# Gathered rows take the open slot that was filled longest ago, in place of a list of slots walked in turn

## The chip, the cores and the metric

The kernel runs on one core of one Trainium2 chip. The metric is the device time of one execution in microseconds: a median over several executions, and for the rows of a trace the time of one profiled execution. Everything is float32.

## What is computed

Two layers of a hybrid trunk run over 128 prompt tokens and 512 sample tokens. Each layer has three mixers (gated delta rule, retention, gated linear attention), a gated merge, and then a layer of retrieved experts, which is what this change is about:

```
def block(xb):                                   # xb: 128 tokens x 1024
    qry = (xb @ wq).reshape(128, 8, 2, 64)
    s = einsum('prsk,snk->prsn', qry, subkeys)   # two scores per head, 128 keys each
    s1, i1 = top_k(s[:, :, 0], 16); s2, i2 = top_k(s[:, :, 1], 16)
    top_s, top_pos = top_k(all 256 sums s1 + s2, 16)
    idx = rows of the tables for the 16 best pairs
    gate = softmax(top_s)
    u = take(u_tab, idx); act = gelu(einsum('prkd,pd->prk', u, xb))
    v = take(v_tab, idx)
    return einsum('prk,prkd->pd', gate * act, v)
```

So each of the 128 tokens of a block has 8 heads of 16 rows, taken from a first table (peer_u, for the dots) and again from a second one (peer_v, for the sum). A row has 1024 numbers, 4 KB. There are 5 blocks: the prompt block (e = 0) and four sample blocks (e = 1 to 4).

## The kernel before

One gather fetches one row for each of the 128 tokens of a block: 128 x 1024 numbers, 512 KB, by an indirect DMA that GpSimd issues (`gather`, L2662). A layer has 5 blocks x 128 rows x 2 tables, so 1280 gathers; 1024 of them belong to the four sample blocks and go out in one fixed order, the list STREAM (L827 to L833).

STREAM has 33 *periods* (n = 0 to 32), one per head of the four blocks and one more. In period n the gathers alternate: a first-table row of head n, a second-table row of head n - 1, sixteen of each (period 0 has only the first, period 32 only the second). Block e's heads are periods 8(e - 1) to 8(e - 1) + 7, so the blocks change in periods 8, 16 and 24. There the first-table rows already belong to the new block while the second-table rows still belong to the old one.

What becomes of a gathered row: VectorE multiplies a first-table row with the block's tokens and sums (`dot`, L2118 to L2121, one instruction of 128 x 1024 and a read of its sum). The 16 dots of a head become 16 coefficients (ScalarE's gelu, then a product on VectorE after the third dot of the next period). A second-table row is then multiplied and summed by TensorE with two matmuls against a diagonal of its coefficients (`add_pe_row`, L1375); in block 1 four rows of 16 are summed by VectorE in place of that (`add_dve_row`, L2097).

Between its dots VectorE does other work in a written order (`head_of_dots`, L2559): the routing of the head after the next, parts of the merge of sample group B (periods 0 to 6), and from period 7 on, one step per dot, a generator of three parts: the finish of the prompt block (`finish(0)`), the residual and layer norm of group B, the finish of block 1. In periods 17 and 25 it finishes blocks 2 and 3.

A gathered row lies in a *slot* of 4 KB per partition. There are 24, made from tiles that are idle for the time: the three states (ST0 to ST2), mod_row (MROW), parts of the arena (U0 to U3, XTRA, LOW, MIXED, GAP), eight pieces of the weight slab, and four of hT. Which gather takes which slot is worked out when the program is built: each block has a list of slots and walks it in turn with a counter of its own (`turn_of`).

```
        RINGS[1] = [ST0, ST1, ST2, MROW, U3, XTRA, U2, LOW, MIXED]
        RINGS[2] = RINGS[1] + [GAP, U0, U1]
        RINGS[3] = RINGS[4] = SHARED + RINGS[2]
```

So block 1 has 9 slots, block 2 has 12, blocks 3 and 4 have 24 (SHARED is the slab and hT). Before a gather is issued, GpSimd waits until the row that held its slot before has been used (`need_slot`, L2651): dot_done for a first-table row, rows_added (TensorE) or axpy_done (VectorE) for a second-table one. GpSimd has one queue: while it waits, every later gather waits behind.

SyncE issues all other loads from one queue too. The norm rows of the experts' finish (`load_norm(l, 1, "E", ...)`, L637) are loaded ahead of the stream. Once the merge of group B is over, SyncE loads the prompt block's tokens and its modulation (`load_expert_block(l, 0)`), then group B's residual, norm rows and modulation.

Of the kernel before, what the change touches and what calls it, by code (L numbers as in the profile page):

```python
# [20 lines left out]
P = 128  # L21
D = 1024
# [133 lines left out]
def trunk_program(nc, A, plan, debug=None):  # L156
    ctx = ExitStack()
    with ctx:
# [128 lines left out]
        resid = {g: Stage(f"resid{g}", csem, plan) for g in GRP}  # L287
        peq = {g: Stage(f"peq{g}", csem, plan) for g in GRP}
# [163 lines left out]
        MASK_AT = 11264  # L452

        @block.sync
        def _(sp):
# [93 lines left out]
            for l in range(DEPTH):  # L549
# [87 lines left out]
                load_norm(l, 1, "E", ln_e_loaded)  # L637
# [7 lines left out]
                load_expert_block(l, 0)  # L645
                load_residual(l, "B")
# [21 lines left out]


        def bank(i, s):  # L670

            return ps[i % 2][:, 0:SET_TOKENS[s]]


        def norm_bank(c, s):

            return ps[6 + c % 2][:, 0:SET_TOKENS[s]]

        def block_no(n, d, s):

            return n if d == 0 else (len(SET_BLOCKS[s]) - 1) - n

        def block_cols(n, d, s):
            b = block_no(n, d, s)
            return slice(b * P, (b + 1) * P)

        def block_of(tile, n, d, s):

            return tile[:, block_no(n, d, s), :]

        def halves(tile, lv, side):

            return tile.rearrange("p h (m a s) -> p (h m) a s", a=2, s=1 << lv)[:, :, side, :]

        def halves4(tile, lv, side):
            return tile.rearrange("p h (m a s) -> p h m a s", a=2, s=1 << lv)[:, :, :, side, :]

        def nodes(tile, lv):
            return tile.rearrange("p h (m t) -> p h m t", t=2 << lv)

        def tiles(names, at):
            out = {}
            for x in names:
                out[x] = view(at, H, P)
                at += MW
            return out, at


        DN = {"raw": view(W0, 2, 520), "conv": view(W0 + 1040, 2, 512), "sq": view(W0 + 2064, 2, TS),
              "rn": view(W0 + 3088, 2, TS), "vT": view(W0 + 4112, H, TS)}  # L710

        DNU = []
        at = W0
        for d in DIRS:
            u, at = tiles(("rep", "brep", "kst", "eGR", "GRm", "NLT", "AT", "X", "XT", "Y", "vb"), at)
            u |= {"kbe": u["rep"], "khat": u["brep"], "qg": u["eGR"], "DT": u["GRm"], "vn": u["X"], "nwT": u["Y"],
                  "ps": ps[4 * d:4 * d + 4]}
            DNU.append(u)
        for x, n in (("g", 32), ("beta", 32), ("adt", 32), ("sp", 32), ("gcs", 96), ("gc", 32), ("eg", 32), ("eG", 32),
                     ("kdec", 32), ("bEg", 32)):  # L720
            DN[x] = arena[:, at:at + n]
            at += n
        PEER_AT = 19968
        assert at <= PEER_AT

        def dn_of(x, s):

            return DN[x][:, 0:8 * len(SET_BLOCKS[s])]

        def dn_by_block(x, s):  # L730

            return dn_of(x, s).rearrange("p (b c) -> p b c", c=8)

        def dn_scalar(x, n, d, s):
# [8 lines left out]
        RT = {"DT": arena[:, W0:W0 + 1024].rearrange("p (d h t) -> p d h t", d=2, h=H),
              "qdec": arena[:, W0 + 1024:W0 + 2048].rearrange("p (d h t) -> p d h t", d=2, h=H), "rs": view(W0 + 2048, 2, TS)}
        RTU = []
        at = W0 + 3072
        for parity in (0, 1):
            RTU.append([])
            for d in DIRS:
                u, at = tiles(("kst", "AT", "khat", "qg"), at)  # L750
                u["ps"] = ps[4 * d:4 * d + 4]
                RTU[parity].append(u)
        assert at <= PEER_AT

        HG = {"q": view(0, H, TS), "G": view(W0, 2 * H, TS), "k": view(W0 + 4096, 2 * H, TS),
              "l1": view(2048, 2, TS), "l2": view(3072, 2, TS)}
        HGU = []
        spare = [2048 + MW * i for i in range(4)] + [16384 + MW * i for i in range(6)]
        for d in DIRS:
            u = {x: view(spare.pop(0), H, P) for x in ("kst", "AT", "eG", "GD", "aux")}  # L760
            u |= {"khat": u["kst"], "qg": u["eG"], "khT": u["GD"], "ps": ps[4 * d:4 * d + 4], "eGt": small[:, 300 + 4 * d:304 + 4 * d]}
            HGU.append(u)

        def hg_pairs(l, s, d):

            return slab_at(l, ("hi", s))[:, 4 * d:4 * d + 4, :].rearrange("p a (h t) -> p a h t", h=H)
        PK = {"acc": view(7168, 2, D), "sc": arena[:, 9216:11264]}
        at = 11264
        for x, n in (("keys", 2 * N_KEYS), ("cand", TOPK * TOPK), ("tv", 2 * TOPK), ("tif", 2 * TOPK), ("fv", TOPK), ("pi", TOPK),
# [2052 lines left out]
```

## Time and profile before

| | us |
|---|---|
| median of 3 runs | 6565.69 (6556.29 to 6578.79) |
| the profiled execution, its own time | 6563.04 |
| span of its trace | 6561.2 |

The 1.84 us between the profiled execution's time and its span lie around the span. The trace gives for each engine the time in which it was busy, for each idle time what ended it, and for a stretch the busy time of each engine, the clock that TensorE was granted, the mean busy share of the 16 DMA engines and the bytes that they moved per second. The share can be a little over 1. "issue" as the end of an idle time means that the engine waited for nothing that the profile shows.

### The profile page before, as it was taken

The numbers are of one execution on the slowest core, as the hardware profiler recorded it, in microseconds if no ns is written. First come the engines' busy times: TensorE is split into PE (matmuls) and PEld (weight loads), VectorE is DVE, ScalarE is ACT, GpSimd is POOL, SyncE is SP. The second block draws the span as 40 slices with busy tenths as digits, with TensorE's granted clock in tenths as the row PEclk, the third lists the DMA queues.
The fourth block names the chain that finished last, engine by engine and source line by source line (L and its number), as shares of the span: only waits on it lengthen the run. The fifth ranks groups of instructions, "written<-read, shape, count | busy, mean of one in ns | idle before, by whom it ended". The sixth has DMA issues, their size and how long they took to land. (4 is left out here: it accounts for less than half of the span.)

```text
span 6561.2 us, 58070 instructions
## 1 busy us (share of the span) xinstructions
PE 5071.0 (77%) x19711; PEld 3042.7 (46%) x19711; DVE 4014.9 (61%) x8527; ACT 1523.9 (23%) x3062; POOL 3085.8 (47%) x2860
## 2 busy tenths in 40 slices
PE   6788998878677686765767799988868768767476
PEld 4665954446543242222347759456644424223122
DVE  3237767657766665654633377678676667667363
ACT  4415312310111111111144153124111112111011
POOL 0010134237566676755720101343656757767375
PEclk8999999989898898987989999998988979989698
DMA  4372166359899898977952611661989989989597
GB/s 161 136 250 82 40 218 207 126 208 368 327 355 359 330 387 331 404 300 289 413 222 103 214 60 50 220 231 39 362 310 353 352 336 369 380 343 411 185 403 318
DMA packets 559875, 1731.14 MB, mean 264 GB/s; under 512 B 49114, under 2 KB 61552, under 8 KB 559400
## 3 DMA queue, kind: packets, MB, share of 16 engines
q0 software_dynamic: 368640, 1342.34, 54.0%
q1 hardware_dynamic: 190942, 385.09, 16.2%
q8 instruction: 160, 2.62, 0.2%
q14 instruction: 133, 1.09, 0.0%
HBM read 1713.52 MB, written 16.35 MB: 264 GB/s over the span
## 5 line engine op out<-in xcount | busy, mean ns | idle before, releaser
L2121 DVE CUSTOM_DVE_ANT_0 arena<-arena 128x1024 f32<-128x1024 f32 x682 | 833.8, 1226 | 523.9 <-DMA arena<-in_peer_u,peer_idxs 522.6
L1375 PE MATMUL ps<-arena 128*128 128x512 f32 x1736 | 889.8, 654 | 332.8 <-DMA arena<-in_peer_v,peer_idxs 187.1
L2665 POOL DMA_INDIRECT arena<-in_peer_u,peer_idxs x682 | 729.5, 1070 | 575.4 <-DVE arena L2121 288.5
L2665 POOL DMA_INDIRECT arena<-in_peer_v,peer_idxs x598 | 688.6, 1152 | 346.0 <-issue 139.3
L1375 PEld LDWEIGHTS ps<-arena 128*128 128x128 f32 x1736 | 342.2, 208 | 856.6 <-issue 724.5
L927 PE MATMUL ps<-hT,slab 128*128 128x512 f32 (+1 forms) x2048 | 590.0, 450 | 24.3 <-DVE arena L2414 14.2
L2121 DVE CUSTOM_DVE_ANT_0 states<-states,arena 128x1024 f32<-128x1024 f32 x298 | 365.7, 1227 | 337.0 <-DMA states<-in_peer_u,peer_idxs 335.7
L1775 ACT ACTIVATE arena<-consts,arena 128x128 f32<-128x128 f32 x960 | 330.0, 393 | 991.8 <-PE ps L1375 560.0
L1375 PE MATMUL ps<-states,arena 128*128 128x512 f32 x632 | 363.3, 708 | 216.5 <-DMA states<-in_peer_v,peer_idxs 159.2
L1286 PE MATMUL ps<-hT,slab 128*128 128x256 f32 (+1 forms) x2304 | 453.0, 351 | 43.3 <-ACT arena L1724 22.2
L1375 PE MATMUL ps<-slab,arena 128*128 128x512 f32 x704 | 360.8, 659 | 154.3 <-ACT arena L1775 83.7
L2665 POOL DMA_INDIRECT states<-in_peer_v,peer_idxs x308 | 360.1, 1169 | 231.9 <-DVE arena L2121 121.1
L927 PEld LDWEIGHTS ps<-hT,slab 128*128 128x128 f32 x2048 | 329.6, 203 | 277.2 <-issue 258.7
L1286 PEld LDWEIGHTS ps<-hT,slab 128*128 128x128 f32 x2304 | 390.6, 195 | 101.5 <-ACT arena L1724 23.0
L2665 POOL DMA_INDIRECT states<-in_peer_u,peer_idxs x298 | 321.4, 1078 | 181.0 <-issue 75.9
L2691 POOL TENSOR_TENSOR arena<-arena,consts 128x512 f32<-128x512 f32 x20 | 26.7, 1348 | 803.8 <-DVE arena L2282 803.6
L2732 POOL TENSOR_TENSOR slab<-slab,arena 128x256 f32<-128x256 f32 x140 | 153.0, 1118 | 447.8 <-ACT slab L1700 447.8
L2121 DVE CUSTOM_DVE_ANT_0 slab<-slab,arena 128x1024 f32<-128x1024 f32 x176 | 215.6, 1225 | 212.6 <-DMA slab<-in_peer_u,peer_idxs 212.1
L1375 PEld LDWEIGHTS ps<-states,arena 128*128 128x128 f32 x632 | 130.6, 220 | 421.8 <-issue 369.8
L1375 PEld LDWEIGHTS ps<-slab,arena 128*128 128x128 f32 x704 | 140.7, 209 | 368.7 <-issue 276.6
L1375 PE MATMUL ps<-mod_row,arena 128*128 128x512 f32 x416 | 217.2, 647 | 71.6 <-DMA mod_row<-in_peer_v,peer_idxs 71.5
L1375 PE MATMUL ps<-hT,arena 128*128 128x512 f32 x352 | 193.6, 692 | 98.2 <-DMA hT<-in_peer_v,peer_idxs 50.2
(320 smaller groups left out, 9085.0 us busy)
## 6 DMA issues: line engine op xcount, KB each, us to landing
slab<-in_w_in SPq DMA_DIRECT2D x88, 2048.0 KB, 9.4
slab<-in_ada_w SPq DMA_DIRECT2D x23, 2048.0 KB, 7.9
arena<-in_w_branch SPq DMA_DIRECT2D x36, 1024.0 KB, 21.2
slab<-in_w_out SPq DMA_DIRECT2D x12, 2048.0 KB, 18.0
slab<-in_peer_wq SPq DMA_DIRECT2D x12, 2048.0 KB, 13.9
arena<-mod_scratch SPq DMA_DIRECT2D x30, 512.0 KB, 12.2
arena<-in_peer_u,peer_idxs POOLq DMA_INDIRECT x682, 6.3
arena<-in_peer_v,peer_idxs POOLq DMA_INDIRECT x598, 6.4
```

Of the source, the lines that this page charges most:

```text
L927: last = mm(bank(i0 + c, s), wt[:, k, c * P:(c + 1) * P], hT[:, k, 0:tn], start=(k == 0), stop=(k == KC - 1))
L1286: last = mm(ps[i % 2][:, 0:tn], slab_at(l, ("merge", g, m, hf))[:, k, c * P:(c + 1) * P], hT[:, k, t0:t0 + tn], start=(k == 0), stop=(k == ...
L1375: last = mm(ps[ACC_BANKS[e][half]][:, :], diag[(added(e, j) - 1) % DIAGS], row(e, 1, j)[:, 512 * half:512 * half + 512], start=(j == PE_RO ...
L1775: fn(diag[(added(e, j) - 1) % DIAGS], C["ident"], ACT.Copy, scale=PK["coef"][:, j:j + 1]).then_inc(diag_ready, 1)
L2121: v.tensor_tensor_reduce(out=row(e, 0, j), in0=row(e, 0, j), in1=h_block(e), scale=1.0, scalar=0.0, op0=ALU.mult, op1=ALU.add, accum_out=p ...
L2665: g_.indirect_dma_start(out=row(e, table, j), out_offset=None, in_=(u_rows, v_rows)[table], in_offset=bass.IndirectOffsetOnAxis(ap=PKU["id ...
L2691: dn.pool.mark(g_.tensor_tensor(U["GRm"], U["GRm"], bc_mid(C[f"neg{d}"], H), ALU.add), ("GRm", d, n))
L2732: hg.pool.mark(g_.tensor_tensor(x, x, halves4(HG["k"][:, H * d:H * d + H, block_cols(n, d, s)], lv, d), ALU.mult), ("XK", lv, d, n))
```

## The change

It has four parts.

1. The slot of a gather of STREAM is the one filled longest ago among the slots that are *open* in its period. OPEN says when a slot is open. In periods 0 to 5 there are 14 open slots, in 6 to 8 ten, in 9 and 10 twelve, in 11 to 15 fourteen, from 16 on twenty-two. The four pieces of hT are no longer slots; four pieces of the arena are new: LN0 and LN1 (where the norm rows of the experts' finish lie), open up to period 5, and BT0 and BT1 (where group B's modulation lies), open up to period 5 and again from 11 on. The prompt block's gathers keep their lists.
2. The norm rows of the experts' finish are loaded later: behind the prompt block's loads, after a wait until the last rows in LN0, LN1, BT0 and BT1 have been used.
3. The sum of the prompt block's two accumulators ("two") leaves `finish(0)` and goes ahead of the first dot of the stream, since one accumulator lies in U1, which is now open from period 0 on.
4. GpSimd's other waits go to where a slot opens: "two" ahead of every use of U1, the residual of the prompt block's finish ("res") when U0 opens, the merge when GAP opens, group B's features ("h") when BT0 and BT1 open.

Two pairs of stages also share their semaphores now (resid and peq of groups P and A), and the slot table stands ahead of SyncE's program, which now reads it.

```diff
+        slabs = slab[:, :, :, :].rearrange("p a k n -> p (a k n)")
+        ring = state_slots + [mod_row[:, :, :].rearrange("p a n -> p (a n)")] + UNIT + [EXTRA]
+        ring += [arena[:, at:at + D] for at in (19456, 8192, 5120, 17408, 18432, 25600, 26624)]
+        ring += [slabs[:, at:at + D] for at in range(0, slabs.shape[1], D)]
+        ST0, ST1, ST2, MROW, U0, U1, U2, U3, XTRA, LOW, MIXED, GAP, LN0, LN1, BT0, BT1 = range(16)
+        SLABS = list(range(16, len(ring)))
+        PROMPT_RINGS = [U3, XTRA, U0, U1, ST0], [U3, XTRA, ST0, ST1, ST2, U2]
+        LAST = R_HEADS * (NB - 1)
+        OPEN = {s: [(0, LAST)] for s in range(len(ring))} | {s: [(2 * R_HEADS, LAST)] for s in SLABS}
+        OPEN |= {U0: [(9, LAST)], GAP: [(9, LAST)], LN0: [(0, 5)], LN1: [(0, 5)], BT0: [(0, 5), (11, LAST)], BT1: [(0, 5), (11, LAST)]}
...
+        for at, (n, e, table, j) in enumerate(STREAM):
+            s = min((s for s in range(len(ring)) if any(a <= n <= b for a, b in OPEN[s])), key=lambda s: (taken[s], s))
+            taken[s] = at + 1
+            for first in (a for a, b in OPEN[s] if 0 < a <= n <= b):
+                if (s, first) not in opened:
+                    opened[s, first] = (e, table, j)
+                    last_before[s] = in_slot.get(s)
+            take(s, e, table, j)
+            if n <= 5 and s in (LN0, LN1, BT0, BT1):
+                last_before[s] = (e, table, j)
...
-                load_norm(l, 1, "E", ln_e_loaded)
...
                 load_expert_block(l, 0)
+                for slot in (LN0, LN1, BT0, BT1):
+                    slot_free(sp, last_before[slot])
+                load_norm(l, 1, "E", ln_e_loaded)
                 load_residual(l, "B")
                 load_residual_mods(l, "B")
...
-        RINGS[1] = [ST0, ST1, ST2, MROW, U3, XTRA, U2, LOW, MIXED]
-        RINGS[2] = RINGS[1] + [GAP, U0, U1]
-        RINGS[3] = RINGS[4] = SHARED + RINGS[2]
...
                     if e == 0:
-                        dve.wait_ge(axpy_done, SLOTS)
-                        dk.mark(tt(acc[:, 0, :], acc[:, 0, :], acc[:, 1, :], ALU.add), "two")
-                        yield
                         w(dk, "two")
...
+                dve.wait_ge(axpy_done, SLOTS)
+                ex[0].dve.mark(tt(PP["acc"][:, 0, :], PP["acc"][:, 0, :], PP["acc"][:, 1, :], ALU.add), "two")
...
-                        if (e, j) == (2, 0):
-                            w(merge["B"].pe, ("pb", 23))
-                        if (e, j) == (2, 5):
-                            w(ex[0].dve, ("xb", "ln"))
...
+                    if slot_of[e, table, j] == U1:
+                        w(ex[0].dve, "two")
+                    opened_slot = opens.get((e, table, j))
+                    if opened_slot == U0:
+                        w(ex[0].dve, "res")
+                    if opened_slot == GAP:
+                        w(merge["B"].pe, ("pb", 23))
+                    if opened_slot in (BT0, BT1):
+                        w(resid["B"].dve, ("h", BLOCKS["B"][-1]))
                     gather(e, table, j)
```

How the order of the instructions moves is shown at two places. The first is GpSimd's queue where period 24 begins. `in_peer_u` is a first-table row, now of block 4, `in_peer_v` a second-table row, still of block 3; ahead of the arrow stands the tile that holds the slot, and behind "waits" what must have happened. Before:

```order
L2665 DMA arena<-in_peer_u,peer_idxs 128x1024 [waits dot_done]
L2665 DMA arena<-in_peer_v,peer_idxs 128x1024 [waits rows_added]
L2665 DMA slab<-in_peer_u,peer_idxs 128x1024 [waits dot_done,routed]
L2665 DMA slab<-in_peer_v,peer_idxs 128x1024 [waits dot_done]
L2665 DMA slab<-in_peer_u,peer_idxs 128x1024 [waits rows_added]
```

And now:

```order
L2686 DMA mod_row<-in_peer_v,peer_idxs 128x1024 [waits rows_added]
L2686 DMA arena<-in_peer_u,peer_idxs 128x1024 [waits dot_done]
L2686 DMA arena<-in_peer_v,peer_idxs 128x1024 [waits rows_added]
L2686 DMA arena<-in_peer_u,peer_idxs 128x1024 [waits dot_done,ex0_dve,routed]
...
L2686 DMA slab<-in_peer_u,peer_idxs 128x1024 [waits dot_done]
L2686 DMA slab<-in_peer_v,peer_idxs 128x1024 [waits rows_added]
```

Before, the rows of block 4 jump to the first slab slots, where the rows of block 3 are just then, and the second-table row in the slab waits for a dot; now first-table rows follow first-table rows in one walk through all slots, and second-table rows follow second-table rows. The second place is SyncE's queue, from the store of group A's residual (x_scratch<-arena) to the loads of group B's residual. Before:

```order
L547 DMA x_scratch<-arena 128x2x1024 [waits residA_dve,residA_act,residA_pe]
L494 DMA arena<-in_ln_g 128x1024
L494 DMA arena<-in_ln_b 128x1024
L460 DMA arena<-in_w_branch 128x4x512
...
L505 DMA arena<-x_scratch 128x1024 [waits ex1_pe,mergeB_pool,xr_P_stored,mergeB_dve,xr_A_stored,mergeB_act,mergeB_pe]
L499 DMA arena<-mod_scratch 128x1024
L535 DMA arena<-x_scratch 128x2x1024
```

And now:

```order
L747 DMA arena<-x_scratch 128x1024 [waits ex1_pe,mergeB_pool,xr_P_stored,mergeB_dve,xr_A_stored,mergeB_act,mergeB_pe]
L741 DMA arena<-mod_scratch 128x1024
L736 DMA arena<-in_ln_g 128x1024 [waits dot_done,rows_added]
L736 DMA arena<-in_ln_b 128x1024
L777 DMA arena<-x_scratch 128x2x1024
```

The two norm loads moved past all the weight loads of group B's merge, to behind the prompt block's tokens and modulation, and the first of them waits for gathered rows to have been used.

## Rows read from the trace of the kernel before

**Rows 1.** The page, busy time of each engine, share of the span, instructions.
```profile
PE 5071.0 (77%) x19711; PEld 3042.7 (46%) x19711; DVE 4014.9 (61%) x8527; ACT 1523.9 (23%) x3062; POOL 3085.8 (47%) x2860
```

**Rows 2.** Stretches of the first layer: periods 1-6, 7-8, 9, 10-15, 16, 17, 18-23, 24, 25.
```profile
core 0: us, PE busy (x) PEld busy (x) DVE busy (x) ACT busy (x) POOL busy (x), PEclk, DMA share, GB/s
...
1746.40:2076.00 329.60, 255.39 (x757) 146.76 (x755) 216.76 (x510) 53.48 (x120) 228.90 (x207) 0.91 0.95 354
2076.00:2212.80 136.80, 86.55 (x164) 34.55 (x164) 88.81 (x189) 18.52 (x39) 70.14 (x66) 0.80 0.89 338
2212.80:2258.80 46.00, 31.30 (x66) 12.59 (x67) 31.75 (x76) 10.42 (x23) 36.25 (x32) 0.85 0.97 361
2258.80:2527.60 268.80, 213.98 (x538) 101.31 (x537) 179.08 (x458) 51.57 (x129) 205.86 (x192) 0.95 0.99 379
2527.60:2591.90 64.30, 40.54 (x75) 15.63 (x73) 31.06 (x80) 9.48 (x22) 31.05 (x32) 0.81 0.72 271
2591.90:2638.60 46.70, 28.94 (x56) 11.20 (x56) 32.15 (x78) 10.01 (x21) 36.90 (x33) 0.86 0.95 344
2638.60:2884.70 246.10, 191.21 (x396) 76.39 (x396) 170.72 (x447) 45.46 (x114) 187.55 (x193) 0.92 1.02 413
2884.70:3014.60 129.90, 57.88 (x72) 19.11 (x72) 31.21 (x83) 8.88 (x21) 29.94 (x32) 0.65 0.42 137
3014.60:3060.30 45.70, 29.45 (x56) 11.35 (x56) 32.00 (x78) 10.01 (x21) 35.91 (x33) 0.85 0.96 353
```

**Rows 3.** Stretches of the second layer: periods 1-6, 7-8, 10-15, 16, 24.
```profile
4932.20:5259.10 326.90, 254.88 (x760) 147.56 (x759) 214.52 (x507) 53.37 (x120) 228.84 (x207) 0.92 0.95 354
5259.10:5399.50 140.40, 91.91 (x168) 36.34 (x166) 90.08 (x192) 18.52 (x39) 69.89 (x65) 0.76 0.89 335
...
5444.90:5719.10 274.20, 218.54 (x539) 102.96 (x540) 179.66 (x461) 51.45 (x129) 212.99 (x193) 0.93 0.99 372
5719.10:5782.80 63.70, 40.63 (x75) 15.83 (x73) 31.08 (x80) 9.48 (x22) 30.48 (x33) 0.81 0.72 274
...
6075.30:6205.10 129.80, 57.52 (x72) 19.12 (x72) 31.24 (x83) 8.88 (x21) 30.00 (x33) 0.64 0.42 137
```

**Rows 4.** Stretches of the gathers alone (L2665): us, GpSimd busy (count), clock, DMA.
```profile
1746.40:2076.00 329.60, 213.73 (x192) 0.91 0.95 354
...
2638.60:2884.70 246.10, 187.55 (x193) 0.92 1.02 413
```

**Rows 5.** The gathers of period 24: idle time before them (us, times), time to landing.
```profile
  DVE arena L2121: 87.9, 15
...
DMA to landing us min/median/max: 4.1/4.5/7.2
```

**Rows 6.** GpSimd in order of time, period 24: start, us, instruction, idle time before.
```profile
2894.64 0.94 POOL L2665 DMA_INDIRECT slab<-in_peer_u,peer_idxs  x1 [0.30 <-issue]
2901.32 0.94 POOL L2665 DMA_INDIRECT slab<-in_peer_v,peer_idxs  x1 [5.74 <-DVE arena L2121]
2902.56 0.94 POOL L2665 DMA_INDIRECT slab<-in_peer_u,peer_idxs  x1 [0.30 <-issue]
```

**Rows 7.** The gathers of periods 1 to 6: idle time before them (us, times).
```profile
  DVE arena L2097: 30.5, 14
  PE ps L1375: 20.5, 9
```

**Rows 8.** SyncE's queue in order of time, first of these loads and the last three.
```profile
2091.26 0.34 SPq L505 DMA_DIRECT2D arena<-x_scratch  x1
...
2093.99 1.68 SPq L499 DMA_DIRECT2D arena<-mod_scratch  x3
```

**Rows 9.** VectorE in order of time: the accumulators' sum, group B's first residual step.
```profile
2110.46 1.21 DVE L2528 TENSOR_TENSOR arena<-arena 128x1024 f32<-128x1024 f32 x1
...
2139.70 0.68 DVE L1947 TENSOR_TENSOR arena<-ps,arena 128x512 f32<-128x512 f32 x1
```

**Rows 10.** Line 1940, group B's features: duration ns, first and last start.
```profile
L1940 DVE TENSOR_TENSOR arena<-arena x2: 1225/1226/1226, 2240.9 to 2258.0; 128x1024 f32<-128x1024 f32 x2
```

**Rows 11.** DMA in periods 7 and 8: queue of SyncE (packets, MB, share); loads, landing.
```profile
q1 hardware_dynamic: 4235, 11.59, 22.0%
...
arena<-mod_scratch SPq DMA_DIRECT2D x5, 512.0 KB, 16.8
```

More of the change, by code:

```diff
@@ new lines, in trunk_program, with take @@
+        slot_of, held_before, times_in = {}, {}, {}
+        in_slot, filled, taken, opened, last_before = {}, [0] * len(ring), [0] * len(ring), {}, {}
+        def take(s, e, table, j):
+            slot_of[e, table, j], held_before[e, table, j] = s, in_slot.get(s)
+            in_slot[s] = (e, table, j)
+            filled[s] += 1
+            times_in[e, table, j] = filled[s]
+        for table in (0, 1):
+            for j in range(SLOTS):
+                own = PROMPT_RINGS[table]
+                take(own[j % 4 if table == 0 and j < FIRST_DOTS else j % len(own)], 0, table, j)
@@ new lines, in added, with slot_free @@
+        def added(e, j):
+            if e == 0:
+                return j + 1
+            own = PE_ROWS if on_pe(e, j) else DVE_ROWS
+            before = R_HEADS * sum(len(own[x]) for x in range(1, e)) + j // TOPK * len(own[e]) + own[e].index(j % TOPK) + 1
+            return before if on_pe(e, j) else SLOTS + before
+        def slot_free(eng, row):
+            e, table, j = row
+            if table == 0:
+                eng.wait_ge(dot_done, e * SLOTS + j + 1)
+            else:
+                eng.wait_ge(rows_added if on_pe(e, j) else axpy_done, added(e, j))
@@ new lines, in head_slots, with pair_slots, need_row, row @@
+        def head_slots(r):
+            return slice(TOPK * r, TOPK * r + TOPK)
+        def pair_slots(q):
+            return slice(2 * TOPK * q, 2 * TOPK * q + 2 * TOPK)
+        DOTS_AT = {"rtp": 44, "rt": 3, "rto": 12, "hgp": 4}
+        SUMS_AT = {"hgo": 18, "merge": 3}
+        def need_row(eng, l, e, table, j):
+            s = slot_of[e, table, j]
+            eng.wait_ge(gathered[s], l * (16 * filled[s]) + 16 * times_in[e, table, j])
+        def row(e, table, j):
+            return ring[slot_of[e, table, j]]
@@ L695, in halves4 @@
[L695 to L722, printed above, removed]
@@ L743, in trunk_program @@
[L743 to L762, printed above, removed]
@@ L2651, in need_slot @@
             def need_slot(e, table, j):
[L2653 to L2660 removed]
+                if held_before[e, table, j] is not None:
+                    slot_free(pool, held_before[e, table, j])
             def gather(e, table, j):
```

266 lines of the change are left out of this document (133 added, 133 removed).

## The prediction

> **What bounds the kernel now.** I read the page first, then the stretches of the first layer, then what GpSimd waited for in the worst stretch, then the same stretches of the second layer. Over the whole span no engine is full: TensorE is busy 77%, VectorE 61%, GpSimd 47% [rows 1]. So the bound has to be looked for stage by stage, and the stage of this change is the stream of gathers: 33 periods per layer, of 32 gathers each (16 in the first and the last), all issued by GpSimd in one fixed order. The stretches are cut where the first gather of a period starts; that 192 gathers lie in the first of them shows that it holds six periods [rows 4].
>
> The reader is to see three kinds of stretch [rows 2]. In periods 18 to 23 the transfers are the limit: DMA share 1.02, 413 GB/s, 246.1 us, so 41.0 us a period. GpSimd is full there too, with 187.55 us in 193 gathers [rows 4], 0.97 us each, and nearly all the rest is the 0.30 us between two instructions. In periods 1 to 6 the DMA share is 0.95 and the gathers are mixed with weight loads: 329.6 us, 54.9 a period. And there are holes: period 24 takes 129.9 us at a DMA share of 0.42, period 16 takes 64.3 at 0.72, periods 7 and 8 together 136.8 at 0.89. The second layer shows the same holes within 4 us [rows 3].
>
> The cause of the hole stands in GpSimd's own rows: in period 24 it sat idle 87.9 us before 15 gathers, each time until a dot of VectorE had ended [rows 5]. The order of time shows the pattern [rows 6]: gathers go out in pairs, and the second-table gather of a pair (in_peer_v) starts only 6.7 us after the first-table gather (in_peer_u) did. That gather has to land (median 4.5 us here, [rows 5]) and be summed before the next may start. The code says why. Blocks 3 and 4 share one list of slots, but each block walks it with its own counter. In period 24 the rows of block 4 begin at the list's start while the rows of block 3 still walk it from where they are, which is the same place: 16 of the 32 gathers take the slot that the gather just before them filled. Working out the table gives 4 such gathers in period 16, 4 in period 8, 16 in period 24, and none elsewhere.
>
> **The change part by part.** All sums are against the profiled execution, 6563.0 us, which is 2.7 under the median of the three runs.
>
> *Period 24.* Taking the slot filled longest ago, every gather of this period reuses a slot filled 22 gathers before. The cover for the landing is then as good as in periods 18 to 23, where the distance was 24. So 129.9 becomes 41.0: -88.9, and -88.8 in the second layer [rows 2, 3]. Ends: 41.0, and 46.7 as in period 17, which follows a hole and carries the finish of a block.
>
> *Period 16.* Eight slots are fresh and the rest 22 old, so nothing waits. Its neighbours before it, periods 10 to 15, take 268.8 / 6 = 44.8 us, and 45.7 in the second layer. I take these: -19.5 and -18.0. Ends: 41.0 and 46.7, so -23.3 to -17.6.
>
> *Periods 7 and 8.* Ten slots instead of nine, and no slot taken twice running. But the stretch also carries 11.59 MB of other loads, 22.0% of it [rows 11], so it can't shrink to steady periods. Its DMA work is 0.89 x 136.8 = 121.8 us; at the share of 0.99 that periods 10 to 15 reach, 123.0. The 1.05 MB of the norm rows are now loaded here, at 0.220 x 136.8 / 11.59 = 2.6 us per MB: 2.7. That gives 125.7, so -11.1; the second layer, 140.4 us at 0.89, gives 128.9, so -11.5. Ends: -14.7 (share 1.02) and -3.
>
> *Periods 1 to 6.* Fourteen slots instead of nine, ten from the third gather of period 6. GpSimd stood 30.5 us behind VectorE's row sums and 20.5 behind TensorE's in this stretch [rows 7], mostly at a period's start, where the first summed row needs its coefficient. With 14 slots those stalls go, but the DMA share is already 0.95. At 0.99 the stretch takes 316.3 us: -13.3, and -13.2 in the second layer. Ends: 0, and -22.6 at 1.02.
>
> *Periods 9 to 15, 17 to 23, 25 to 32.* Twelve to 14 slots instead of 12, and 22 instead of 24. I take 0. From 12 slots to 24 a period shortens by 44.8 - 41.0 = 3.8 us, so two slots fewer may cost 0.6 us in each of 15 periods, 9.5 in all, at most; and periods 17 and 25 (46.7 and 45.7) may fall to 41.0 when no hole precedes them, 10.4 less.
>
> *The sum of the two accumulators* leaves the finish of the prompt block and goes ahead of the first dot: 1.21 us [rows 9], taken away in period 7 and added in period 0. The fifth gather of period 0 waits for it, and behind that wait the whole stream is queued; before, nine gathers could go out ahead of the first dot, now four. With 14 slots the stream makes this up while VectorE works on the first rows. I take 0, with up to 4 us.
>
> *SyncE's queue.* The two norm loads (512 KB each) now stand between the prompt block's loads and those of group B's residual, behind a wait for four slots. SyncE came to this place at 2091.26 us [rows 8]. The slots' last rows belong to period 5, and that ended one period before 2076.0, at about 2021 [rows 2], so the wait is over before it begins. Behind it, group B's loads start some 1.2 us later. VectorE needs them at 2139.70 [rows 9], 44 us after the last of these loads was issued at 2095.7, and such loads land in 16.8 [rows 11]: hidden. If they came later, VectorE would stand, and all dots behind it.
>
> *GpSimd's wait for group B's features* ahead of period 11's first gather: the last of these VectorE steps starts at 2258.0 [rows 10], and period 11 begins some 45 us later (2212.8 + 46.0 + 44.8 is 2303.6). Both move together. Hidden.
>
> Sum: 88.9 + 19.5 + 11.1 + 13.3 = 132.8 in the first layer, 88.8 + 18.0 + 11.5 + 13.2 = 131.5 in the second: 264.3 us. 6563.0 - 264.3 = **6299 us**, 4.0% faster. All of it is time on the path: after the hole GpSimd issues at its smallest spacing again, so nothing is caught up later.
>
> **The rivals.**
>
> *B, the gathers refill no faster than in the mixed stretches.* Period 9 is a refill after a hole and moves 361 GB/s, 46.0 us; periods 1 to 6 move 354. If that is a ceiling for any stretch with changing work, period 24 falls to 46.0 (-83.9), period 16 to 46.0 (-18.3), periods 7 and 8 to 136.8 x 338 / 354 + 2.7 = 133.3 (-3.5), and periods 1 to 6 keep their time: 105.7 a layer, 6352 us. For it: every stretch after a hole is slow. Against it: periods 18 to 23 hold 413 GB/s for 246 us. The Trainium skill has such a limit (DMA: Bandwidth & Descriptors, section Bandwidth): some 358 GB/s of HBM per core, below the 435 of the fabric. By that rule period 24, 16.8 MB, would take an estimated 47 us; the trace's 413 GB/s speaks against it.
>
> *C, the waits are all that counts.* If the 51.0 us of waits in periods 1 to 6 go entirely, periods 7 and 8 fall to 92 (twice period 9), period 16 to 41.0, and periods 17 and 25 to 41.0: 51.0 + 44.8 + 23.3 + 88.9 + 10.4 = 218.4 a layer, 6126 us. Against it: a gather takes GpSimd 1.11 us in periods 1 to 6 (213.73 / 192) and 0.97 in the steady ones, so the transfers hold it up there as well.
>
> *D, slower.* The wait for four slots on SyncE's single queue holds group B's loads so long that VectorE stands at the residual. It decides from 2139.7 - 2095.7 - 16.8 = 27 us of delay on; each further us costs one in each layer. To end slower the hold must pass 27 + 132 = 159 us; at 180 us the kernel takes 6563 + 2 x 21 = 6605. Against it: the rows waited for were gathered 70 us before SyncE comes there.
>
> *E, no change.* Something behind the stream sets the end, or the slots collide as before. Then 6563. Against it: the slot table shows no distance under 10.
>
> **How the numbers follow.** The forecast has 0.66, B 0.20, C 0.08, D 0.03, E 0.03. The range goes from 6235 (nearly all low ends together: 88.9 + 23.3 + 14.7 + 22.6 + 10.4 = 159.9 a layer, 6243) to 6365, which takes in B and some of the costs of fewer slots. C, D and E stay outside, 0.14. About 0.3% (20 us) is what a measurement of this kernel can tell from no change. Faster: 0.66 + 0.20 + 0.08 = 0.94; same 0.03; slower 0.03.
>
> **What would show it.** Right: no period of 130 us; period 24 near 41 us at a DMA share of 1.02; period 16 near 45; GpSimd's idle time before gathers nearly all 0.30 us from period 11 on. Forecast against B: GB/s in period 24, 413 or 360. Forecast against C: periods 1 to 6 near 316 us or near 279. Wrong: VectorE standing for loads at the residual (D), or GpSimd waiting longest for anything but a dot or a row sum. The prediction fails if period 24 stays above 60 us, or if periods 18 to 32 lengthen with 22 slots by more than 10 us.

## The result and the profile after

The changed kernel takes **6215.6 us** (median of 4 runs, 6200.88 to 6221.84) against 6570.8 for the kernel before in the same series (4 runs, 6556.29 to 6578.79): a ratio of **0.9459**, 95% interval 0.9434 to 0.9483. The forecast was 6299 with a range from 6235 to 6365: the sign came, and the gains of periods 16 and 24, but the whole gain is larger than the range allowed. The profiled execution has a span of 6215.8 us, 345.4 less than before. The page's row of busy times, to be laid beside [rows 1]:

```profile
PE 4986.7 (80%) x19711; PEld 3032.5 (49%) x19711; DVE 4012.9 (65%) x8527; ACT 1524.0 (25%) x3062; POOL 3063.8 (49%) x2860
```

The work is the same (GpSimd 3063.8 us instead of 3085.8, VectorE 4012.9 instead of 4014.9, with equal counts); nearly all that has gone is waiting. TensorE's busy time fell by 84.3 us with equal counts, and its mean granted clock over the span is 0.915 instead of 0.898. Where the waiting went, the stretches show. They are cut again where the first gather of a period starts. First layer, periods 1-6, 7-8, 9, 10, 16, 18-23 and 24, with the columns of [rows 2]:

```profile
1759.00:2046.60 287.60, 241.04 (x750) 144.99 (x748) 212.27 (x505) 53.09 (x119) 226.10 (x207) 0.93 1.01 402
2046.60:2160.00 113.40, 81.62 (x157) 32.95 (x158) 81.80 (x181) 18.41 (x38) 72.25 (x65) 0.85 0.98 387
2160.00:2213.40 53.40, 35.31 (x73) 13.93 (x71) 38.11 (x86) 10.74 (x24) 36.45 (x33) 0.84 1.00 389
2213.40:2261.80 48.40, 39.08 (x111) 21.10 (x112) 36.00 (x88) 12.07 (x27) 37.43 (x32) 0.89 0.97 364
...
2483.80:2524.60 40.80, 31.55 (x68) 12.91 (x68) 28.55 (x77) 9.27 (x21) 31.04 (x33) 0.96 1.02 412
...
2570.00:2813.30 243.30, 189.71 (x392) 76.56 (x392) 169.29 (x441) 45.33 (x114) 184.73 (x193) 0.92 1.03 415
2813.30:2854.50 41.20, 31.52 (x64) 12.55 (x64) 28.67 (x77) 8.67 (x20) 31.47 (x32) 0.92 1.02 415
```

Second layer, periods 1-6, 7-8 and 24, beside [rows 3]:

```profile
4771.70:5063.60 291.90, 243.71 (x752) 144.87 (x751) 213.53 (x504) 53.47 (x120) 231.36 (x207) 0.92 1.01 397
5063.60:5179.10 115.50, 81.80 (x163) 32.57 (x162) 83.99 (x185) 18.31 (x38) 70.52 (x65) 0.86 0.98 380
...
5822.30:5862.60 40.30, 31.32 (x64) 12.38 (x64) 28.74 (x77) 8.68 (x20) 30.53 (x32) 0.92 1.03 416
```

Against the forecast, term by term, in us (first layer / second layer):

| periods | before | forecast of the change | after | measured change |
|---|---|---|---|---|
| 1-6 | 329.6 / 326.9 | -13.3 / -13.2 | 287.6 / 291.9 | -42.0 / -35.0 |
| 7-8 | 136.8 / 140.4 | -11.1 / -11.5 | 113.4 / 115.5 | -23.4 / -24.9 |
| 9-10 | 93.8 / 95.6 | 0 | 101.8 / 101.8 | +8.0 / +6.2 |
| 11-15 | 221.1 / 223.9 | 0 | 222.0 / 210.6 | +0.9 / -13.3 |
| 16 | 64.3 / 63.7 | -19.5 / -18.0 | 40.8 / 41.1 | -23.5 / -22.6 |
| 24 | 129.9 / 129.8 | -88.9 / -88.8 | 41.2 / 40.3 | -88.7 / -89.5 |
| all 33 | 1605.8 / 1608.9 | -132.8 / -131.5 | 1434.4 / 1427.6 | -171.4 / -181.3 |

The stream fell by 352.7 us in all and the span by 345.4. The difference lies ahead of the first layer's stream, which begins at 1730.5 us instead of 1719.9; over the profiles of the experiments it begins between 1719.1 and 1735.3, so this is not put down to the change.

Period 24 is the forecast's own number. In GpSimd's order of time, the rows that answer to [rows 6], every gather is now 0.30 us behind the one before it, where a second-table gather stood 5.74 us for a dot:

```profile
2823.43 1.88 POOL L2686 DMA_INDIRECT slab<-in_peer_u,peer_idxs  x1 [0.31 <-issue]
2825.62 0.94 POOL L2686 DMA_INDIRECT slab<-in_peer_v,peer_idxs  x1 [0.30 <-issue]
2826.86 0.94 POOL L2686 DMA_INDIRECT slab<-in_peer_u,peer_idxs  x1 [0.31 <-issue]
```

The whole loss and gain can be read from one view: what GpSimd waited for before the gathers, over the whole stream of the first layer (us, times). Before:

```profile
  DVE arena L2121: 137.9, 24
  PE ps L1375: 65.9, 111
  DVE arena L2097: 44.6, 18
  DVE arena L2140: 1.6, 1
  DVEq L2049: 1.1, 1
```

After (L2148 is the dot, L1402 and L2124 are the row sums of TensorE and VectorE, L2647 is the sum "two"):

```profile
  PE ps L1402: 31.2, 54
  DVE arena L2124: 22.3, 9
  DVE arena L2647: 3.3, 1
  DVE arena L2167: 3.3, 3
  DVE arena L2148: 0.4, 1
  DVE small L1936: 0.3, 1
```

Each time holds the 0.30 us between two gathers, so the part that is waiting is 251.1 - 155 x 0.30 = 204.6 us before and 60.8 - 69 x 0.30 = 40.1 after: 164.5 less, of the 171.4 by which this layer's stream became shorter. Waits for dots are gone, 137.9 to 0.4; of the waits for row sums about half is left.

### The profile page after: what moved, and what is told of

The parts are those of the page before. It is cut to its first block and busy times, and to the rows that moved or that the text cites. A ratio compares the mean times of both kernels' runs of the same rounds, so it can differ in the third digit from the quotient of the medians.

```text
span 6215.8 us, 58182 instructions
## 1 busy us (share of the span) xinstructions
PE 4986.7 (80%) x19711; PEld 3032.5 (49%) x19711; DVE 4012.9 (65%) x8527; ACT 1524.0 (25%) x3062; POOL 3063.8 (49%) x2860
## 5 line engine op out<-in xcount | busy, mean ns | idle before, releaser
L1402 PE MATMUL ps<-arena 128*128 128x512 f32 x2152 | 1070.3, 641 | 288.4 <-DMA arena<-in_peer_v,peer_idxs 149.8
L2148 DVE CUSTOM_DVE_ANT_0 arena<-arena 128x1024 f32<-128x1024 f32 x794 | 970.0, 1225 | 500.5 <-DMA arena<-in_peer_u,peer_idxs 498.5
L2686 POOL DMA_INDIRECT arena<-in_peer_u,peer_idxs x794 | 863.6, 1088 | 554.4 <-DVE arena L2148 288.5
L2686 POOL DMA_INDIRECT arena<-in_peer_v,peer_idxs x710 | 774.9, 1091 | 414.0 <-issue 178.2
L1402 PEld LDWEIGHTS ps<-arena 128*128 128x128 f32 x2152 | 420.5, 204 | 905.5 <-issue 755.3
L2148 DVE CUSTOM_DVE_ANT_0 states<-states,arena 128x1024 f32<-128x1024 f32 x294 | 359.6, 1224 | 233.0 <-DMA states<-in_peer_u,peer_idxs 231.1
L1402 PE MATMUL ps<-slab,arena 128*128 128x512 f32 x776 | 379.8, 632 | 104.4 <-ACT arena L1802 61.1
L2686 POOL DMA_INDIRECT states<-in_peer_v,peer_idxs x252 | 299.0, 1186 | 120.7 <-issue 56.4
L1402 PE MATMUL ps<-mod_row,arena 128*128 128x512 f32 x456 | 246.1, 666 | 111.6 <-ACT arena L1802 59.9
L2148 DVE CUSTOM_DVE_ANT_0 slab<-slab,arena 128x1024 f32<-128x1024 f32 x190 | 232.6, 1224 | 154.4 <-DMA slab<-in_peer_u,peer_idxs 153.9
L1402 PE MATMUL ps<-states,arena 128*128 128x512 f32 x456 | 243.8, 663 | 103.1 <-DMA states<-in_peer_v,peer_idxs 50.1
L1402 PEld LDWEIGHTS ps<-slab,arena 128*128 128x128 f32 x776 | 149.0, 201 | 331.5 <-issue 276.2
L974 PE MATMUL ps<-hT,slab 128*128 128x128 f32 (+1 forms) x768 | 220.8, 449 | 36.0 <-issue 23.6
L1321 PE MATMUL ps<-arena 128*128 128x256 f32 (+1 forms) x1152 | 235.2, 348 | 9.1 <-DVE arena L2547 4.8
```

What stands on the lines that cost most here:

```text
L974: last = mm(bank(h, s), wt[:, k, h * P:(h + 1) * P], hT[:, k, 0:tn], start=(k == 0), stop=(k == KC - 1))
L1321: last = mm(ps[2 + i % 2][:, 0:tn], slab_at(l, ("branch", g, m, hf))[:, k, c * P:(c + 1) * P], BT[g][:, m * H + k, :], start=(k == 0), sto ...
L1402: last = mm(ps[ACC_BANKS[e][half]][:, :], diag[(added(e, j) - 1) % DIAGS], row(e, 1, j)[:, 512 * half:512 * half + 512], start=(j == PE_RO ...
L2148: v.tensor_tensor_reduce(out=row(e, 0, j), in0=row(e, 0, j), in1=h_block(e), scale=1.0, scalar=0.0, op0=ALU.mult, op1=ALU.add, accum_out=p ...
L2686: g_.indirect_dma_start(out=row(e, table, j), out_offset=None, in_=(u_rows, v_rows)[table], in_offset=bass.IndirectOffsetOnAxis(ap=PKU["id ...
```

## The experiments

The theories: IN FLIGHT (with more slots more gathers are on their way at once, and GpSimd's waits, not the DMA's busy share, say what a stretch can lose), against several in which the busy share is the used part of a limit, or in which the even spacing of the slots does it, or VectorE's other work, or the bytes. The series of runs of before that stand beside them have medians of 6570.2, 6566.1 and 6570.8 us.

**1. The counter alone.** The kernel before, with blocks 3 and 4 walking their common list by one counter.

```diff
-            key = ("P", table) if e == 0 else e
+            key = ("P", table) if e == 0 else min(e, 3)
```

> The kernel before, with one edit: blocks 3 and 4 walk their common list of 24 slots with one counter, so no gather of period 24 takes the slot of the gather before it. All else as before. If the hole of period 24 is time on the path and only that double walk makes it, period 24 falls from 129.9 us to 41 (40 to 46), every other period keeps its time within 2 us, and the kernel takes 2 x 89 = 178 us less, about 6393. If what the hole holds back is caught up later, or something else bounds the end, less than 100 us are gained and periods 25 to 32 lengthen.

6386.0 us (6376.8 to 6403.31), ratio 0.9715 [0.9698, 0.9731]. Period 24 takes 41.1 and 40.8 us at 409 and 411 GB/s, and periods 7-8 (138.6 and 140.4) and 16 (65.1 and 64.3) stay as they were. So one line, the colliding counter, is half of the gain, and it lies on the path whole: the median falls by 184.2 us where the two periods lose 177.8. One part of the expectation missed in the profiled run, the slowest of the four: periods 26-32 of the second layer took 278.8 us instead of 263.2. GpSimd waited for no slot there beyond its 0.30 us; its own gathers took 215.8 us instead of 200.1, the kind of longer gathers that the last section describes, and in the first layer the same periods kept their time (265.1 against 265.4).

**2. The rule with the old number of slots.** The changed kernel with 9, 12 and 20 open slots, and the norm loads at their old place.

```diff
-        OPEN |= {U0: [(9, LAST)], GAP: [(9, LAST)], LN0: [(0, 5)], LN1: [(0, 5)], BT0: [(0, 5), (11, LAST)], BT1: [(0, 5), (11, LAST)]}
+        OPEN |= {U0: [(9, LAST)], U1: [(9, LAST)], GAP: [(9, LAST)], LN0: [], LN1: [], BT0: [], BT1: []}
...
+                load_norm(l, 1, "E", ln_e_loaded)
...
-                for slot in (LN0, LN1, BT0, BT1):
-                    slot_free(sp, last_before[slot])
-                load_norm(l, 1, "E", ln_e_loaded)
```

> The changed kernel with its rule, but without the new slots: 9 open in periods 0 to 8, 12 in 9 to 15, 20 from 16 on; norm rows loaded early, as before. Theory IN FLIGHT (the number of open slots sets what a stretch moves): periods 1 to 6 go back to 330 and 327 us in the two layers, periods 7 and 8 together stay under 122, 16 and 24 stay near 41; in all some 6216 + 2 x 45 = 6306. Rival RULE (the order of reuse and the moved waits and loads made the gain, not the number of slots): periods 1 to 6 stay under 300 us and the kernel within 15 us of 6216.

6299.58 us (6295.24 to 6312.4), ratio 0.9586 [0.957, 0.9602]. Its stretches of periods 1-6 and 7-8, first layer:

```profile
1754.20:2084.90 330.70, 259.36 (x770) 150.93 (x769) 217.15 (x513) 53.48 (x120) 234.66 (x208) 0.91 0.95 351
2084.90:2200.90 116.00, 81.86 (x164) 32.95 (x162) 83.07 (x181) 18.41 (x38) 68.26 (x66) 0.88 0.96 366
```

The rule closes the three changes of block (7-8 to 116.0 and 118.6, 16 to 45.6 and 40.9, 24 to 40.4 and 40.1), and periods 1-6 stay at 330.7 and 329.8: what they lost in the changed kernel comes from the slots. In medians the counter is worth 184 us, the rest of the rule with the old number of slots 86 more, and the slots the last 84.

**3. Ten slots, and 4. twelve slots in periods 0 to 5.** As experiment 2, but with U1 open from the start as in the change, BT0 and BT1 from period 11 on (ten slots) or also in 0 to 5 (twelve); the norm loads again early.

```diff
-        OPEN |= {U0: [(9, LAST)], GAP: [(9, LAST)], LN0: [(0, 5)], LN1: [(0, 5)], BT0: [(0, 5), (11, LAST)], BT1: [(0, 5), (11, LAST)]}
+        OPEN |= {U0: [(9, LAST)], GAP: [(9, LAST)], LN0: [], LN1: [], BT0: [(11, LAST)], BT1: [(11, LAST)]}
...
+        OPEN |= {U0: [(9, LAST)], GAP: [(9, LAST)], LN0: [], LN1: [], BT0: [(0, 5), (11, LAST)], BT1: [(0, 5), (11, LAST)]}
```

> The changed kernel with 10 open slots in periods 0 to 8 (U1 added to the nine, LN0, LN1, BT0 and BT1 closed there), norm rows loaded early; from period 9 on as in the changed kernel. Ten slots give an even distance: first-table rows follow first-table rows. IN FLIGHT: one slot more than nine takes about a fifth of the 42 us that five slots took off periods 1 to 6: 315 to 325 us there, kernel near 6216 + 2 x 32 = 6280. Rival EVEN (a first-table row need no longer wait for a summed row, and that is the gain): periods 1 to 6 at 285 to 300 us, kernel near 6225.

> The changed kernel with 12 open slots in periods 0 to 5 (LN0 and LN1 closed, BT0 and BT1 open) and ten in 6 to 8, norm rows loaded early; from 9 on as in the changed kernel. IN FLIGHT: periods 1 to 6 lie between ten slots (316 us) and fourteen (288 to 292), near 302; kernel near 6235. If two more slots beyond 12 gain nothing there, 288 to 293 us and 6216.

6250.75 us (6242.81 to 6261.99), ratio 0.9514 [0.9498, 0.953], with ten; 6224.66 us (6221.65 to 6229.11), ratio 0.9481 [0.9465, 0.9497], with twelve. Periods 1-6 of the first layer with ten slots:

```profile
1763.90:2079.70 315.80, 245.96 (x746) 144.07 (x746) 216.03 (x502) 52.97 (x119) 231.32 (x208) 0.93 0.97 365
```

And with twelve:

```profile
1753.30:2054.30 301.00, 245.79 (x746) 145.06 (x745) 215.02 (x502) 53.08 (x119) 228.90 (x207) 0.91 0.99 383
```

With experiment 2 and the changed kernel these make four rows (waits: GpSimd's idle time behind row sums and dots in the stretch; landing: median from issue to landing; first layer but for the second number):

| slots | periods 1-6, us | DMA share | GB/s | waits | landing |
|---|---|---|---|---|---|
| 9 | 330.7 / 329.8 | 0.95 | 351 | 48.4 | 6.2 |
| 10 | 315.8 / 316.3 | 0.97 | 365 | 32.0 | 6.5 |
| 12 | 301.0 / 299.4 | 0.99 | 383 | 13.9 | 8.7 |
| 14 | 287.6 / 291.9 | 1.01 | 402 | 6.8 | 9.3 |

From 9 slots to 14 the time falls by 43.1 us and the waits by 41.6, which holds for IN FLIGHT. TensorE's granted clock does not make it: it was 0.91 with 9 slots and with 12, which lie 29.7 us apart. The rival EVEN falls at ten slots, where it had 285 to 300 us. But the step from nine to ten is one slot and brings 14.9 us, the other two steps are two slots each and bring 14.8 and 13.4. With nine slots a first-table row takes the slot of a second-table row, with ten one of its own table's; part of the first step may come from that, and no run here tells the two apart. In the stair of experiment 5 nine slots lie evenly between eight and ten. Ten slots came out some 30 us below the total expected of it.

**5. A stair of slots in the steady stretch.** The changed kernel with 14 open slots in periods 19-20, 12 in 21-22, 10 in 23-24, 9 in 26-27 and 8 in 28-29, where hardly any other load runs (1.02 MB in 26-27). One profiled run, 6300.74 us.

```diff
+        OPEN |= {s: [(2 * R_HEADS, 18), (25, 25), (30, LAST)] for s in SLABS}
+        OPEN |= {s: [(9, 20), (25, 25), (30, LAST)] for s in (U0, GAP)}
+        OPEN |= {s: [(0, 22), (25, 25), (30, LAST)] for s in (LOW, MIXED)}
+        OPEN |= {XTRA: [(0, 25), (30, LAST)], U3: [(0, 27), (30, LAST)]}
```

> The changed kernel with slots closed in steps in the steady periods, where hardly any other load runs: 14 open in periods 19 and 20, 12 in 21 and 22, 10 in 23 and 24, all 22 in 25, 9 in 26 and 27, 8 in 28 and 29, 22 from 30 on. It measures what the DMA share says of the room that is left. IN FLIGHT: fewer slots move fewer bytes while the share falls much less: 415 GB/s at share 1.02 with 22, at 10 slots some 350 GB/s with a share still over 0.92, at 8 slots 300 GB/s over 0.85; the busy time per MB grows from 2.47 us to 2.7 and more. Rival SHARE (the step that the prediction took: the share is the part of the limit that is used): share and GB/s fall together, so that GB/s divided by the share stays at 405 within 2% on every step.

Its five steps in the first layer, two periods each:

```profile
2608.00:2690.30 82.30, 65.30 (x135) 26.18 (x133) 58.06 (x150) 15.14 (x38) 62.79 (x64) 0.92 1.03 416
2690.30:2777.50 87.20, 62.94 (x132) 24.91 (x132) 56.94 (x150) 15.03 (x38) 65.79 (x64) 0.92 1.00 388
2777.50:2867.20 89.70, 64.36 (x127) 24.82 (x128) 55.86 (x149) 14.55 (x37) 64.31 (x64) 0.90 0.98 369
2911.50:3009.90 98.40, 67.69 (x128) 24.64 (x127) 57.27 (x152) 14.54 (x37) 69.23 (x64) 0.90 0.94 353
3009.90:3108.80 98.90, 65.57 (x129) 24.21 (x128) 57.03 (x149) 14.55 (x37) 68.42 (x64) 0.91 0.91 339
```

Read the last two columns: from 14 slots to 8 the rate falls by 19% (416 to 339) and the share by 12% (1.03 to 0.91). If the share were the used part of a limit, 339 GB/s would stand at 0.84. Nine slots give 0.94 at 353 without any weight load, which is the 0.95 at 354 of periods 1-6 before [rows 2]: that pair of numbers is the mark of nine slots, not of the mixed work. Fourteen slots carry as much as 22 do (415). The fall is smaller than IN FLIGHT had expected (350 at ten slots, 300 at eight).

**6. Two slots earlier.** U0 and GAP open from period 8 on, so period 8 has twelve slots in place of ten.

```diff
-        OPEN |= {U0: [(9, LAST)], GAP: [(9, LAST)], LN0: [(0, 5)], LN1: [(0, 5)], BT0: [(0, 5), (11, LAST)], BT1: [(0, 5), (11, LAST)]}
+        OPEN |= {U0: [(8, LAST)], GAP: [(8, LAST)], LN0: [(0, 5)], LN1: [(0, 5)], BT0: [(0, 5), (11, LAST)], BT1: [(0, 5), (11, LAST)]}
```

> The changed kernel with U0 and GAP open from period 8 on in place of 9, so twelve slots there in place of ten. It asks what holds periods 7 to 10, which take 58, 55, 53 and 48 us against 41 in the steady ones. If it is the slots (IN FLIGHT): period 8 falls by 4 to 7 us in each layer, kernel near 6205. If it is VectorE's chain of the residual and finish steps between its dots (BUSY VECTORE): period 8 stays within 2 us of 55.5 and the kernel within 5 us of 6216.

6204.13 us (6191.88 to 6208.25), ratio 0.9452 [0.9437, 0.9468], not to be told from the changed kernel. Period 8 falls from 55.4 and 56.0 us to 50.6 and 49.2, and period 9 grows from 53.3 and 53.5 to 55.6 and 56.3: about half of what one period wins the next gives back. Period 8 did what IN FLIGHT expected, but over periods 7 to 10 only 1.0 and 2.7 us are left of it.

**7. More slots from period 11 on, and 8. no more than 14.** Experiment 7 is experiment 6 with four further pieces of the arena from period 11 and the slab from 13; experiment 8 is the changed kernel without slab slots.

```diff
+        OPEN |= {s: [(13, LAST)] for s in SLABS}
+        OPEN |= {s: [(11, LAST)] for s in RESID}
...
-        OPEN = {s: [(0, LAST)] for s in range(len(ring))} | {s: [(2 * R_HEADS, LAST)] for s in SLABS}
+        OPEN = {s: [(0, LAST)] for s in range(len(ring))} | {s: [] for s in SLABS}
```

> As the run with U0 and GAP open from period 8 on, and more slots later: four more pieces of the arena (24576, 27648, 28672 and 29696, free once group B's residual is done) from period 11 on, and the slab from 13 on in place of 16. So 18 slots in periods 11 and 12, 26 from 13 on. IN FLIGHT with the saturation at 14 slots that the stairs showed: periods 11 to 15 gain nothing beyond 5 us in a layer, and the kernel is where the run with U0 and GAP early is. If more than 14 slots still help there, periods 11 to 15 fall from 222 and 211 to 205 us in both layers, kernel 10 to 20 us faster than that run.

> The changed kernel without the slab's eight slots: fourteen open from period 11 to the end, in place of 22 from 16 on. By the stairs (14 slots moved 416 GB/s, as many as 22) periods 16 to 32 keep their time within 5 us a layer, and the kernel its 6216 within 10 us. If the lead of 22 slots is needed where a block changes or where VectorE finishes a block (periods 16, 17, 24, 25), those four lengthen by 3 us or more each: 25 us or more in all.

6202.71 us (6193.92 to 6215.1), ratio 0.9454 [0.9438, 0.9471], with more; 6202.87 us (6178.67 to 6221.29), ratio 0.9446 [0.9416, 0.9477], with 14 to the end. Periods 16-32 take 675.5 and 681.4 us with 14 slots, 681.1 and 680.7 with 22; periods 11-15 take 211.1 and 213.0 with 18 to 26 slots, 212.9 and 206.0 with the 14 of experiment 6. Slots beyond 14 show no gain.

**9. More bytes in periods 7 and 8.** SyncE stores the constants three times (1.39 MB each) into memory that nothing reads, behind group B's loads.

```diff
                 load_residual_mods(l, "B")
+                for i in range(3):
+                    sp.dma_start(extra_dram[l, i], consts[:, :]).then_inc(extra_stored, 16)
```

> The changed kernel with three more transfers in periods 7 and 8 of each layer: SyncE stores the constants (128 x 2708 numbers, 1.39 MB) three times into memory that nothing reads, right behind the loads of group B's residual. 4.16 MB a layer. BYTES (periods 7 and 8 are as long as their bytes take at the best rate of a steady stretch, 413 GB/s): 4.16 / 413 = 10.1 us more a layer, so 113.4 becomes 123.5 and 115.5 becomes 125.6, and the time 6216 + 20 = 6236, ratio 0.949. WAITS (the stretch is as long as VectorE's and TensorE's steps that free the slots; GpSimd waits some 23 us in it, and transfers have that room): both stretches keep 113.4 and 115.5 within 3 us, and the time stays at 6216, ratio 0.946.

6227.19 us (6208.26 to 6240.15), ratio 0.9482 [0.9456, 0.9508]. Periods 7-8 of both layers:

```profile
2043.90:2170.30 126.40, 85.99 (x158) 34.32 (x158) 83.10 (x181) 18.31 (x38) 71.07 (x65) 0.82 0.98 382
5056.70:5181.70 125.00, 85.70 (x160) 34.55 (x159) 83.04 (x181) 18.31 (x38) 69.92 (x66) 0.84 0.98 384
```

They grow by 13.0 and 9.5 us where BYTES had 10.1, and WAITS none. GpSimd's gathers take no longer themselves; its waits behind row sums and dots rise from 24.9 to 39.1 us, because rows land later. Periods 9 and 10 give nothing of it back (102.5 and 101.4 us against 101.8 and 101.8). So in periods 7 and 8 added transfers cost what they take at the best rate, and they show as waits for slots. That is not the whole of what holds these periods: they move only 380 to 387 GB/s in the changed kernel, and one wait of 8.15 us for a row sum of TensorE stands in period 8. The total rose by less than the 20 us expected and can't be told from the changed kernel's.

**10. Experiments 6 and 8 together.**

> The changed kernel with two edits together: U0 and GAP open from period 8 on in place of 9, and no slab slots at all, so 14 slots to the end. Each alone could not be told from the changed kernel. IN FLIGHT (14 slots saturate the transfers): periods 18 to 32 keep their time within 3 us, 7 to 10 shorten by no more than 2 us, time 6203 to 6216, ratio 0.944 to 0.946. SLAB NEEDED (22 slots give something that 14 don't): periods 16 to 32 lengthen by over 5 us a layer, time over 6225.

6199.58 us (6194.65 to 6217.0; 5 runs), ratio 0.9447 [0.9429, 0.9466]. Periods 7-10 shortened by 1.1 and 3.8 us against the changed kernel and 18-32 by 4.6 and 2.7, somewhat more than IN FLIGHT allowed, and nothing lengthened as SLAB NEEDED had it. It is the lowest median of all, with eight slots fewer at the end, and its interval holds the changed kernel's 0.9459: no version here is shown to beat the change.

## Why the prediction was wrong, and where it was right

**Right: the hole of period 24.** Forecast 41.0, measured 41.2 and 40.3, and experiment 1 shows that the counter made it and, by its median, that nothing behind it takes the time back. Rival B, a ceiling of 354 to 361 GB/s for stretches with changing work, falls: periods 16 and 24 move 412 and 415, and periods 1-6, the most mixed of all, 402. The Trainium skill (Perfetto Trace Analysis, section Roofline) says that one core alone can draw more than its share of 358 GB/s, bounded by its 16 DMA engines at some 435; these rows agree, up to 421 in single slices below. The limit of 358 that the prediction named from the Trainium skill (DMA: Bandwidth & Descriptors, section Bandwidth) is passed here, and the measurement decides.

**The step that failed: "With 14 slots those stalls go, but the DMA share is already 0.95. At 0.99 the stretch takes 316.3 us".** It read the share as the used part of a limit and so let the transfers take back most of the 51.0 us of waits [rows 7]. They took back next to nothing. After, in periods 1-6, the gathers alone (columns as in [rows 4]):

```profile
1759.00:2046.60 287.60, 211.75 (x192) 0.93 1.01 402
```

And what GpSimd waited for before them, and the time to landing:

```profile
  DVE arena L2124: 4.4, 3
  PE ps L1402: 2.4, 6
...
DMA to landing us min/median/max: 5.1/9.3/13.6
```

The 192 gathers cost GpSimd 211.75 us where they cost 213.73 [rows 4], and the waits went from 51.0 to 6.8, or from 44.1 to 4.1 without the 0.30 us in each: 40.0 of waits gone for 42.0 of time. In the second layer it was 39.1 for 35.0. The 1.11 us per gather, which the forecast took against rival C, is still there, so it was no sign of transfers without room. Rival C had 51.0 for this term and was closer than the forecast; but its 92 us for periods 7-8 leave out that the stretch's bytes don't shrink, and its 10.4 for periods 17 and 25 came to 1.2 + 1.1.

That there was room could have been read in the kernel before. Its DMA view of periods 1-6 in 40 slices, busy tenths and GB/s:

```profile
DMA  9988999998999999599999999998979998989989
GB/s 410 412 349 265 358 416 419 349 374 288 331 379 308 405 415 413 181 325 382 327 378 344 394 410 418 309 358 310 371 245 357 410 417 288 351 310 324 361 289 410
```

The same view of the changed kernel:

```profile
DMA  9999999999999999999999999999999999989999
GB/s 410 407 418 397 349 413 413 416 421 420 416 418 387 398 415 419 420 418 419 419 364 399 365 417 411 420 419 420 421 418 416 415 411 419 399 297 340 391 338 393
```

Before, slices that read 9 move anything from 308 to 419 GB/s: with nine slots the DMA engines can count as busy and yet move less. The Trainium skill (Perfetto Trace Analysis, section Identifying the Most-Contended Engine) warns of this: for DMA, go by the bytes moved over a peak, since with 16 engines occupancy misleads. Experiment 5 agrees: at a share of 0.91 the rate was 339 GB/s, at 1.03 it was 416.

**The same step in periods 7 and 8.** The forecast gave 125.7, which the share of 0.89 seemed to say; measured 113.4. Most of the gain is the rule and not the slots: with nine slots experiment 2 already reaches 116.0 and 118.6. Two floors come nearer than the share: the waits alone (136.8 less some 47), 89.5 us, and the bytes at the best steady rate, (136.8 x 338 / 1000 + 1.05) MB / 413 GB/s = 114.5 us; in the second layer the bytes give 116.4, measured 115.5. That they fit is in part luck. The changed kernel moves 113.4 x 387 / 1000 = 43.9 MB in these periods and not 47.3, and at 387 GB/s; periods 9 and 10 move 38.4 MB instead of 33.5 and lengthen. Experiment 6 went below that floor (110.0 and 110.4), as more bytes passed into period 9. Over periods 7 to 10 together the gain is 15.3 and 18.7 us, the forecast had 11.1 and 11.5, and the floor of the bytes, (79.7 + 1.05) / 413 = 195.6 us, stays 20 us under the 215.2 measured. What holds the rest of these periods is open.

In periods 1-6 the bytes (116.7 MB, 282.5 us) and the waits (329.6 - 44.1 = 285.5) lie together, and 287.6 came; in the second layer 280 and 285, and 291.9 came.

**Smaller misses.** Period 16: the forecast took its neighbours' 44.8 where GpSimd's waits, gone entirely, leave 40.8. Periods 9 and 10, costed at nothing, lengthened by 8.0 and 6.2 us: before, they followed the hole of period 8, and GpSimd waited about 1 us in them; now they carry 4.9 MB more, and it waits 8.3 us (10.7 with the 0.30 us in each); experiment 6 moves part of that wait from period 8 to 9. Periods 11-15, also costed at nothing, gave 13.3 us in the second layer and none in the first; with the same slots from period 11 on they took between 204.1 and 222.0 us over the changed kernel and the experiments, so this can't be put down to the change. Periods 17-23 and 25-32, costed at nothing too, came out 4.7 and 3.8 us shorter: 22 slots instead of 24 cost nothing.

**Rivals D and E didn't come.** In periods 7 to 9 VectorE waits for gathered rows, each time under 4 us, and never for a load at the residual, whose first step (L1974) waits once for a matmul of TensorE (us in total, times, longest):

```profile
DVE arena L2148 <- DMA arena<-in_peer_u,peer_idxs: 25.4, 18, 2.7
DVE states L2148 <- DMA states<-in_peer_u,peer_idxs: 16.7, 11, 3.5
DVE arena L1974 <- PE ps L1333: 4.6, 1, 4.6
```

SyncE's wait for four slots costs nothing, as forecast: it issues the norm loads at 2063.32 us, 0.16 us after it is done with the load before them. The wait for "two" in period 0 shows with 3.3 us (2.0 in the second layer), within the 4 us allowed.

## What to carry to other kernels

In a stream that one queue issues in order, add up the queue's waits in a stretch and, apart from that, divide the stretch's bytes by the best rate that a steady stretch of the same profile holds; don't read the room that is left from the DMA's busy share. The larger of the two results is an estimate, found here after the fact: it came within 7 us in periods 1-6, some 5 us too high in period 24 (46.5, from 129.9 - 83.4) and 20 us too low over periods 7-10, and bytes can pass from a stretch into the next. A buffer list walked by two counters makes a hole where the walks cross; taking the buffer filled longest ago closes it. Raise the number of buffers until the rate stops rising (14 here) and no further.

## What the runs showed of the hardware

The number of slots for 512 KB gathers still moves the rate when the DMA engines read as over 0.9 busy: 339, 353, 369, 388 and 416 GB/s with 8, 9, 10, 12 and 14 slots. With 14, rows land later (9.3 us instead of 6.3 in periods 1-6), yet more arrive. By an estimate from these medians, 192 x 6.3 / 329.6 = 3.7 gathers were on their way at a time there before, and 192 x 9.3 / 287.6 = 6.2 after.

Periods 13 to 15, in which GpSimd hardly waits for a slot, take about 40 us in about half of the profiles and 42 to 45 in the others, often several in a row. Period 13 of the run with twelve slots, in the first layer, and period 15 in the second:

```profile
2355.50:2395.40 39.90, 32.15 (x70) 13.36 (x69) 28.46 (x73) 7.76 (x19) 30.14 (x32) 0.91 1.03 420
...
5451.90:5496.00 44.10, 32.05 (x66) 12.48 (x65) 28.28 (x73) 5.88 (x17) 34.34 (x33) 0.92 1.00 382
```

In the faster one the second-table gathers cost GpSimd 0.94 us (at most 1.02) and rows land after 7.6 us; in the slower one many cost more, up to 1.9, and rows land after 5.9. So in the slower one GpSimd's own instructions are longer, while the transfers are not fuller. What lengthens them was not found. In the faster periods two limits lie together, 32 x (0.94 + 0.30) = 39.7 us for GpSimd and 16.76 MB at 420 GB/s = 39.9 for the transfers, and no run here tells which of them holds.
